# A planner that shares one DMA pipe, and four weight loads that wait for input tiles

## The chip, the cores and the metric

The kernel runs on the 8 cores of one Trainium2 chip. Every core takes one of the 8 batch rows and runs the same program; the cores do not talk to each other. The metric is device time in microseconds of the slowest core. Before the change the median is 786.73 us (two runs, 784.94 and 788.52).

## The reference

One layer of a streaming encoder, per batch row with 2048 tokens of 1024 channels:

```
h    = rms_norm(x, norm_pre)
proj = h @ w_in                       # 1024 x 5648: qA fA iA gA | qB kB vB gB aB | zA zB
branch A: HGRN2 recurrence  (4 heads of 128): q = silu(qA), forget gate from sigmoid(fA), k = 1 - forget, v = iA
branch B: gated linear attention (4 heads, dk 64, dv 128): gate from a rank-16 projection of aB
o_a  = head_rms_norm(o_a) * silu(gA);  o_b likewise with gB     # both chunkwise, chunk 64, carried state
y    = sigmoid(zA) * (o_a @ w_branch_a) + sigmoid(zB) * (o_b @ w_branch_b)
x    = x + rms_norm(y @ w_out, norm_post)
out  = x + sigmoid(x @ w_ple_gate) * rms_norm(p @ w_ple, norm_ple)
```

## The kernel before

All work is written as a list of operations (`P.add`), each with an engine, a cost and the names of what it reads and writes. An operation depends on the last writer of each name it reads; one that writes a name depends on that name's last writer and on everything that has read it since (`add`). A planner, `schedule`, then fixes one order per engine. It is a greedy list scheduler: among all operations whose dependencies are placed, it takes the one that can start earliest by its own cost figures, ties going to the longer remaining path. On ACT it adds 1.3 us to the start of an operation that would change the activation table set ("tanh", "ln", "sig"). The engines then run their lists in order, with semaphore waits for each dependency; a DMA's dependants wait for its landing. An order is executed as planned, also where a cost figure was off: what stands at the head of an engine's list holds up all that stands behind it.

A DMA has two costs in the plan: the time that its issue takes on SP or POOL (`occ`) and its latency (`lat`, 2 us plus bytes at 200 GB/s). In the plan before, every DMA has this latency to itself, however many others are under way.

The stages, in program order:

- **Phase 0** (lines 465 to 508). Sixteen tiles of x, 128 tokens each (512 KB), go from HBM into three buffers xs0 to xs2 (SP queue). ACT squares and sums a tile (L487), takes Ln and Exp for the inverse root (L490, L493), DVE scales it to bf16 (L496), TensorE transposes it in 8 pieces (L503), DVE copies it into hT (L506). Four tiles make one quarter of hT: hT0 to hT3. A later x tile is loaded into a buffer once L487 and L496 have read the earlier one.
- The four column groups of w_in for branch A (q, f, v, g: `wa_load` 0 to 3; 2 MB of float32 each, cast to 1 MB of bf16 on the way) are loaded through the POOL queue into bufX, called alongside x tiles 0 to 3, with no dependency.
- **Branch A**, then **branch B** (`gla_branch`). `prep(s)` makes q and k of 512 tokens: per block of 128 channels two products of 8 matmuls (L428 in the trace, the helper `mm_acc`; banks 0 and 1), Tanh of both (L574 for q, L576 for f), Ln (L578), a scan on DVE (L589), two Exp (L593, L596), and products on DVE (L606, L609, L612). `tile(t)` takes 128 tokens: v and g products (bank 2; L639, L643 on ACT), k transposed (L652), scores (L670), outputs (L681, L697), state updates (L707, L719, L725), norm and gate (L730 to L743), transposed result (L750, L753). Branch A has 4 blocks per quarter, branch B 2.
- The weights of branch B are loaded when phase 0 has released its buffers (the memset L768 on POOL, then four POOL DMAs); those of the z gates are loaded during branch B.
- A barrier, then **C1**: w_a and w_b come through two staging buffers and are scaled (L415 on POOL, L419 on DVE), w_out and others are loaded at the same time; the z products, branch products and their gated sum. A barrier, then **C2**: per 128 tokens the output projection, norm, residual, gate product and the store; w_g is loaded at its start through POOL. C2 begins with x and p tiles on SP; L886 sums squares, L894 on POOL takes the inverse root, L915 casts p, L902 adds the residual, the gate product is L950 (also shown as L428).

All DMA issues stand under line 399 in the trace.

Of the kernel before, what the change touches and what calls it, by code (L numbers as in the profile page):

```python
# [23 lines left out]

class Op:
    __slots__ = ("idx", "eng", "fn", "reads", "writes", "raw", "oth", "need_inc",
                 "dma_key", "dma_cnt", "inc_cnt", "cost", "lat", "tset", "deps", "prio", "line", "start", "bind")


def c_pe(cols):  # L30
# [15 lines left out]
class Prog:  # L46
# [19 lines left out]
    def add(self, eng, fn, reads=(), writes=(), dma_key=None, force=False, cost=0.3, lat=None, tset=None):  # L66
        if self.max_ops is not None and len(self.ops) >= self.max_ops and not force:
            return None
        op = Op()
# [11 lines left out]
        op.cost = cost  # L81
        op.lat = cost if lat is None else lat
        op.tset = tset
        raw, oth = set(), set()
        for r in op.reads:
            if r in self.last_writer:
# [48 lines left out]
    def schedule(self):  # L135
# [18 lines left out]
            return order  # L154
        finish = [0.0] * n
        free = {e: 0.0 for e in ENGS}
        cur_tset = [None]
        ready = {e: [] for e in ENGS}
        for op in ops:
# [3 lines left out]
        while left:  # L163
            best = None
            for e in ENGS:
                for op in ready[e]:
                    r = 0.0
                    rb = None
                    for d in op.deps:
                        f = finish[d] + (0.0 if (ops[d].eng == e and ops[d].dma_key is None) else 0.15)  # L170
                        if f > r:
                            r = f
                            rb = d
                    s = max(free[e], r)
                    op.bind = rb if r >= free[e] else -1
                    if e == "act" and op.tset is not None and cur_tset[0] is not None and cur_tset[0] != op.tset:
                        s += TSWITCH
                    key = (s, -op.prio, op.idx)
                    if best is None or key < best[0]:
                        best = (key, op)  # L180
            (s, _, _), op = best
            e = op.eng
            ready[e].remove(op)
            if e == "act" and op.tset is not None:
                cur_tset[0] = op.tset
            if op.bind == -1:
                op.bind = ("eng", order[e][-1].idx if order[e] else None)
            else:
                op.bind = ("dep", op.bind)
            op.start = s  # L190
            free[e] = s + op.cost
            finish[op.idx] = s + op.lat
            order[e].append(op)
            left -= 1
            for sidx in succ[op.idx]:
                ndeps[sidx] -= 1
                if ndeps[sidx] == 0:
                    ready[ops[sidx].eng].append(ops[sidx])
# [107 lines left out]
def build_nc(debug=False, max_ops=None, do_schedule=True):  # L306
# [36 lines left out]
    P = Prog()  # L343
    P.max_ops = max_ops
    P.do_schedule = do_schedule
    with contextlib.ExitStack() as st:
# [46 lines left out]
        def dma(dst, src, key=None, reads=(), writes=(), q="sp", nbytes=65536):  # L393
            if key is None:
                ukey[0] += 1
                key = "u%d" % ukey[0]
            lat = 2.0 + nbytes * 128 / 200e3
            occ = 0.15 if q == "sp" else 0.8
            P.add(q, lambda e: e.dma_start(out=dst, in_=src), reads=reads, writes=writes, dma_key=key,
                  cost=occ, lat=lat)  # L400

        stage_ctr = [0]

# [66 lines left out]
        dma(gpre_bc, gpre_d.partition_broadcast(128).rearrange("p a b -> p (a b)"), writes=["gpre_bc"], nbytes=4096)  # L470
        ph0_res = ["gpre_bc", "junk0"]

        def wa_load(grp):
            c0_ = grp * 512
            dma(bufX[:, :, c0_:c0_ + 512], win_v[:, :, c0_:c0_ + 512], writes=["bufX_%d" % grp], q="pool",
                nbytes=8 * 1024)

        for t in range(NT):
            sl3 = t % 3
# [2 lines left out]
            ph0_res += [xr, hr, sr + "a", sr + "b", sr + "c"]  # L482
            tpb = bankb(6 + sl).rearrange("p (k c) -> p k c", k=8)
            dma(xs[sl3], x_d[t * 128:(t + 1) * 128, :], xr, writes=[xr], nbytes=4096)
            if t < 4:
                wa_load(t)
            P.add("act", lambda e, sl=sl, sl3=sl3: e.activation(out=junk0, in_=xs[sl3], func=AF.Square,  # L487
                                                               accum_out=st0[sl][:, 0:1]),
                  reads=[xr], writes=["junk0", sr + "a"], cost=c_act(D, acc=True))
# [547 lines left out]
```

How the kernel before makes its waits and increments, by code:

```python
        def run(engname, eng):  # L221
            waited = {}
            for op in order[engname]:
                for d in prog._sync_deps(op):
                    if d.dma_key is not None:
                        sem, val, k = key_sem[d.dma_key], 16 * d.dma_cnt, "d_" + d.dma_key
                    else:
                        sem, val, k = eng_sem[d.eng], d.inc_cnt, "s_" + d.eng
                    if waited.get(k, 0) >= val:
                        continue
                    waited[k] = val
                    eng.wait_ge(sem, val)
                if op.fn is None:
                    continue
                ins = op.fn(eng)
                if op.dma_key is not None:
                    ins.then_inc(key_sem[op.dma_key], 16)
                elif op.need_inc:
                    ins.then_inc(eng_sem[op.eng], 1)
```

## Time and profile before

| | |
|---|---|
| median of the runs | 786.73 us |
| the profiled execution's own time | 786.63 us |
| its span (slowest core, core 3) | 785.0 us |
| spans of the other cores | 771.3 to 780.3 us |
| TensorE busy | 633.1 us (81%) |
| VectorE / ScalarE / GpSimd busy | 404.7 / 368.4 / 261.0 us |
| mean granted TensorE clock, core 3 | 0.934 |

The span runs from the first to the last instruction of the core; 1.6 us of the time lie outside it. A busy TensorE counts matmuls that are under way, at whatever clock was granted. Idle time of an engine matters only where the other engines wait for it. All rows below are of core 3.

### The profile page before, as it was taken

What the parts mean: (1) busy time and instruction counts of PE and PEld (TensorE: products, weight loads), DVE (VectorE), ACT (ScalarE), POOL (GpSimd) and SP (SyncE); (2) the same over time, 40 slices, a digit from 0 to 9 for tenths busy, and PEclk for the clock granted to TensorE, in tenths of its full rate; (3) what the DMA queues carried; (4) which work ended last, traced back from release to release, by engine and by line L of the source; (5) the groups of instructions that cost most, each with busy time, mean ns of one, the idle gap of its engine ahead of it and who ended that gap; (6) DMA issues with size and microseconds to landing.
All of it is one profiled execution on the core that took longest, in us unless ns stands there. A gap on an engine that the chain in (4) does not pass through costs nothing.

```text
span 785.0 us, 12662 instructions; the slowest of 8 cores (771.3 to 785.0 us)
## 1 busy us (share of the span) xinstructions
PE 633.1 (81%) x3560; PEld 298.9 (38%) x3560; DVE 404.7 (52%) x739; ACT 368.4 (47%) x881; POOL 261.0 (33%) x272
## 2 busy tenths in 40 slices
PE   0357798897898799899866399999996888888884
PEld 0124353453343354354422144444442333433331
DVE  0438685687754564575421222222221577777674
ACT  2457676776654736484520122222222555555552
POOL 3000253263456423444540322222223433333231
PEclk9969798998999999999979699999999899999997
DMA  8983390000441700000029500000004633333331
GB/s 174 198 200 117 43 122 1 2 2 1 55 55 14 96 2 1 1 2 1 2 72 205 126 1 1 1 1 1 0 1 96 144 103 115 121 121 108 109 107 55
DMA packets 28820, 50.51 MB, mean 64 GB/s; under 512 B 3264, under 2 KB 20816, under 8 KB 28752
## 3 DMA queue, kind: packets, MB, share of 16 engines
q0 software_dynamic: 17088, 16.33, 15.4%
q1 hardware_dynamic: 11664, 33.37, 13.4%
q8 instruction: 31, 0.51, 0.3%
q14 instruction: 37, 0.30, 0.1%
HBM read 57.63 MB, written 8.39 MB: 84 GB/s over the span
## 4 chain that ended last, share of the span: by engine, by line
PE 58%; DMA 13%; ACT 9%; DVE 8%; issue 7%; POOL 3%; DVEq 0%; ACTq 0%; SPq 0%; POOLq 0%
PE bank L428 51%; DMA arena<-w_in 6%; DVE arena L955 3%; DMA arena<-w_a 2%; DMA arena<-w_b 2%; PE bank L707 2%; PE bank L697 2%; DMA arena<-p 2%; ACT arena L730 1%; DVE arena L944 1%; PE bank L681 1%; PE bank L750 1%; ACT arena L930 1%; DVE arena L645 1%; DVE arena L589 1%
## 5 line engine op out<-in xcount | busy, mean ns | idle before, releaser
L428 PE MATMUL bank<-arena 128*128 128x512 bf16 (+1 forms) x2280 | 545.4, 395 | 69.8 <-DVE arena L419 17.8
L428 PEld LDWEIGHTS bank<-arena 128*128 128x128 bf16 (+1 forms) x2280 | 221.7, 101 | 350.7 <-issue 126.7
L725 POOL TENSOR_TENSOR arena<-arena 128x512 bf16<-128x512 f32 (+1 forms) x64 | 54.2, 847 | 113.1 <-DVE arena L719 58.1
L841 ACT ACTIVATE arena<-bank 128x512 f32<-128x512 f32 x32 | 19.1, 597 | 131.8 <-POOL arena L849 124.2
L849 POOL TENSOR_TENSOR arena<-arena 128x512 bf16<-128x512 f32 x32 | 40.4, 1264 | 114.5 <-DVE arena L847 114.5
L719 DVE SCALAR_TENSOR_TENSOR arena<-arena,bank 128x128 f32<-128x128 f32 x192 | 56.5, 341 | 39.5 <-PE bank L707 38.1
L845 DVE TENSOR_TENSOR arena<-arena,bank 128x512 f32<-128x512 f32 x32 | 22.0, 687 | 105.3 <-PE bank L428 104.4
L743 POOL TENSOR_TENSOR arena<-arena 128x512 bf16<-128x512 f32 x32 | 43.6, 1362 | 22.3 <-DVE arena L739 19.8
L503 PE MATMUL bank<-arena 128*128 128x128 bf16 x128 | 13.1, 269 | 39.4 <-DVE arena L496 34.8
L902 POOL TENSOR_TENSOR arena<-arena 128x1024 f32<-128x1024 f32 x16 | 38.6, 2412 | 18.5 <-DVE arena L898 9.3
L736 POOL TENSOR_TENSOR arena<-arena 128x4 f32<-128x4 f32 x32 | 32.3, 1010 | 25.8 <-DVE arena L733 25.5
L955 DVE TENSOR_TENSOR arena<-arena 128x512 f32<-128x512 f32 x32 | 37.2, 1165 | 6.9 <-ACT arena L952 6.8
L730 ACT ACTIVATE arena<-bank 128x128 bf16<-128x128 f32 x128 | 33.6, 279 | 13.1 <-PE bank L697 12.7
L639 ACT ACTIVATE arena<-bank 128x512 bf16<-128x512 f32 x32 | 19.1, 597 | 40.2 <-PE bank L428 36.6
L589 DVE TENSOR_TENSOR_SCAN arena<-arena 128x512 f32<-128x512 f32 x24 | 32.0, 1355 | 11.6 <-ACT arena L578 7.8
L952 ACT ACTIVATE arena<-bank 128x512 f32<-128x512 f32 x32 | 19.1, 597 | 39.6 <-PE bank L428 37.4
L959 DVE TENSOR_TENSOR arena<-arena 128x512 f32<-128x512 f32 x32 | 33.9, 1062 | 3.5 <-DVE arena L955 0.5
L707 PE MATMUL bank<-arena 64*128 64x128 bf16 x256 | 25.4, 220 | 12.5 <-DVE arena L719 9.7
L886 ACT ACTIVATE arena<-bank 128x512 bf16<-128x512 f32 x32 | 18.9, 591 | 25.2 <-PE bank L428 24.8
L673 DVE TENSOR_TENSOR arena<-bank,arena 128x512 bf16<-128x512 f32 x32 | 22.0, 687 | 15.6 <-PE bank L681 11.8
L643 ACT ACTIVATE arena<-bank 128x512 f32<-128x512 f32 x32 | 19.1, 596 | 22.4 <-PE bank L428 22.3
L496 DVE SCALAR_TENSOR_TENSOR arena<-arena 128x1024 bf16<-128x1024 f32 x16 | 20.1, 1279 | 16.4 <-ACT arena L493 16.0
(98 smaller groups left out, 713.8 us busy)
## 6 DMA issues: line engine op xcount, KB each, us to landing
arena<-x SPq DMA_DIRECT2D x32, 512.0 KB, 4.4
arena<-w_in POOLq DMA_DIRECT2D x11, 1024.0 KB, 16.5
out<-arena SPq DMA_DIRECT2D x16, 512.0 KB, 2.9
arena<-w_a SPq DMA_DIRECT2D x4, 512.0 KB, 9.3
arena<-w_out POOLq DMA_DIRECT2D x2, 1024.0 KB, 27.3
arena<-w_b SPq DMA_DIRECT2D x4, 512.0 KB, 8.0
arena<-w_g POOLq DMA_DIRECT2D x2, 1024.0 KB, 17.6
arena<-p SPq DMA_DIRECT2D x16, 128.0 KB, 3.2
```

The source lines that it names most:

```text
L428: ins = e.matmul(out, lhsT=l, rhs=r, start=(i == 0), stop=(i == n - 1))
L589: P.add("dve", lambda e, t3=t3, t4=t4: e.tensor_tensor_scan(out=t4, data0=mask01, data1=t3, initial=0.0, op0=ALU.mult, op1=ALU.add), reads ...
L707: ins = e.matmul(pp[:, blk, :], lhsT=kt[pr, h, :], rhs=vbf[pr, h * 128:(h + 1) * 128], start=first, stop=last)
L719: e.scalar_tensor_tensor(out=T_cur[:, blk, :], in0=T_prev[:, blk, :], scalar=ecp[:, blk, pcol:pcol + 1], in1=pp[:, blk, :], op0=ALU.mult, ...
L725: P.add("pool", lambda e, ebc=ebc, Sb_nxt=Sb_nxt, T_cur=T_cur: e.tensor_tensor(out=Sb_nxt[:, 0:nblk, :], in0=T_cur[:, 0:nblk, :], in1=ebc, ...
L730: P.add("act", lambda e, h=h: e.activation(out=junk4[:, h, :], in_=op_[:, h, :], func=AF.Square, accum_out=st4[:, h:h + 1]), reads=["bank5 ...
L736: P.add("pool", lambda e: e.tensor_tensor(out=st4[:, 8:12], in0=st4[:, 4:8], in1=nhalf[:, 0:4], op=ALU.pow), reads=[rst + "b", "nhalf"], w ...
L743: P.add("pool", lambda e: e.tensor_tensor(out=onb, in0=on1.rearrange("p h c -> p (h c)"), in1=G, op=ALU.mult), reads=["on1", rG], writes=[ ...
L849: P.add("pool", lambda e, fb=fb, tok=tok, ta=ta, tb=tb: e.tensor_tensor(out=ypT[:, fb, tok], in0=ta, in1=tb, op=ALU.add), reads=[rta, rtb] ...
L902: P.add("pool", lambda e, sl=sl: e.tensor_tensor(out=xsC[sl], in0=xsC[sl], in1=yo[sl], op=ALU.add), reads=[xr, yr + "h0", yr + "h1"], writ ...
L955: P.add("dve", lambda e, hs=hs, sl=sl: e.tensor_tensor(out=en[sl][:, hs], in0=tgC[sl][:, hs], in1=en[sl][:, hs], op=ALU.mult), reads=["tgC ...
L959: P.add("dve", lambda e, hs=hs, sl=sl: e.tensor_tensor(out=yo[sl][:, hs], in0=en[sl][:, hs], in1=xsC[sl][:, hs], op=ALU.add), reads=["en%d ...
```

## The change

Three things are changed. The planner gets a model of one shared DMA pipe: a DMA with a byte count starts 1.5 us after its issue or when the pipe is free, whichever is later, takes its bytes at 260 GB/s, and is finished 0.5 us later. The issue costs in the plan go from 0.15 to 0.45 us on SP and from 0.8 to 1.1 us on POOL. And `wa_load` gets read names: groups 0 and 1 are added at x tile 2 and read xs0, xs1 and xs2; groups 2 and 3 are added at x tile 4 and read hT0. Priorities still come from the old latencies. No computing instruction is added or removed.

```diff
             op.start = s
             free[e] = s + op.cost
-            finish[op.idx] = s + op.lat
+            if op.dma_key is not None and op.dbytes:
+                t0 = max(s + 1.5, dma_busy[0])
+                dma_busy[0] = t0 + op.dbytes / 260e3
+                finish[op.idx] = dma_busy[0] + 0.5
+            else:
+                finish[op.idx] = s + op.lat
...
             lat = 2.0 + nbytes * 128 / 200e3
-            occ = 0.15 if q == "sp" else 0.8
-            P.add(q, lambda e: e.dma_start(out=dst, in_=src), reads=reads, writes=writes, dma_key=key,
-                  cost=occ, lat=lat)
+            occ = 0.45 if q == "sp" else 1.1
+            o_ = P.add(q, lambda e: e.dma_start(out=dst, in_=src), reads=reads, writes=writes, dma_key=key,
+                       cost=occ, lat=lat)
+            if o_ is not None:
+                nel = 1
+                for s_ in src.shape:
+                    nel *= s_
+                o_.dbytes = max(nel * 4, 16384)
...
-        def wa_load(grp):
+        def wa_load(grp, reads=()):
             c0_ = grp * 512
-            dma(bufX[:, :, c0_:c0_ + 512], win_v[:, :, c0_:c0_ + 512], writes=["bufX_%d" % grp], q="pool",
-                nbytes=8 * 1024)
+            dma(bufX[:, :, c0_:c0_ + 512], win_v[:, :, c0_:c0_ + 512], reads=reads, writes=["bufX_%d" % grp],
+                q="pool", nbytes=8 * 1024)
...
             dma(xs[sl3], x_d[t * 128:(t + 1) * 128, :], xr, writes=[xr], nbytes=4096)
-            if t < 4:
-                wa_load(t)
+            if t == 2:
+                wa_load(0, reads=["xs0", "xs1", "xs2"])
+                wa_load(1, reads=["xs0", "xs1", "xs2"])
+            if t == 4:
+                wa_load(2, reads=["hT0"])
+                wa_load(3, reads=["hT0"])
```

## Rows read from the trace of the kernel before

**Rows 1.** Chain of work that ended last: start us, us, what.

```profile
4.96 49.38 DMA arena<-w_in
...
443.57 151.59 PE bank L428 x688
```

**Rows 2.** Busy time by stretch: us, busy (instructions) of each engine, PEclk, DMA share, GB/s.

```profile
37.00:55.00 18.00, 9.05 (x50) 4.43 (x51) 7.76 (x8) 8.11 (x20) 0.00 (x0) 0.77 0.91 191
...
100.00:120.00 20.00, 17.28 (x136) 9.15 (x134) 17.39 (x37) 15.20 (x43) 12.56 (x11) 0.96 0.86 109
120.00:140.00 20.00, 19.42 (x93) 8.62 (x93) 10.44 (x21) 12.13 (x25) 5.12 (x5) 0.87 0.00 1
...
200.00:240.00 40.00, 32.37 (x209) 16.15 (x208) 29.03 (x61) 24.34 (x55) 21.70 (x20) 0.93 0.40 54
...
320.00:360.00 40.00, 39.97 (x259) 19.62 (x258) 23.68 (x50) 22.60 (x68) 14.65 (x18) 0.96 0.01 2
```

**Rows 3.** Timeline, 31 to 92 us: start, us, engine, line, idle before and its releaser.

```profile
31.76 1.06 ACT L487 ACTIVATE arena<-arena 128x1024 bf16<-128x1024 f32 x1 [8.01 <-DMA arena<-x]
...
33.69 1.28 DVE L496 SCALAR_TENSOR_TENSOR arena<-arena 128x1024 bf16<-128x1024 f32 x1 [5.14 <-ACT arena L493]
...
36.24 0.69 DVE L506 COPY arena<-bank 128x1024 bf16<-128x1024 bf16 x1 [1.26 <-PE bank L503]
...
37.07 3.27 PE L428 MATMUL bank<-arena 128*128 128x512 bf16 x8 [0.94 <-DVE arena L506]
...
40.18 0.61 PE L503 MATMUL bank<-arena 128*128 128x128 bf16 x8
...
54.58 3.57 PE L428 MATMUL bank<-arena 128*128 128x512 bf16 x8 [6.73 <-DMA arena<-w_in]
...
55.58 0.20 ACT L493 ACTIVATE arena<-arena 128x1 f32<-128x1 f32 x1
55.80 1.28 ACT L576 ACT_TABLE_LOAD   x1
...
57.09 0.60 ACT L576 ACTIVATE arena<-bank 128x512 f32<-128x512 f32 x1
...
92.02 0.38 PE L652 MATMUL bank<-arena 128*128 128x128 bf16 x4 [1.57 <-DVE arena L612]
```

**Rows 4.** ACT by line, 36 to 140 us: count, busy us, mean ns, idle before.

```profile
L487 ACT ACTIVATE arena<-arena 128x1024 bf16<-128x1024 f32 x11 | 11.6, 1054 | 13.3 <-DMA arena<-x 13.2
...
L576 ACT ACTIVATE arena<-bank 128x512 f32<-128x512 f32 x9 | 5.4, 597 | 4.3 <-PE bank L428 3.1 <-DVE arena L606 1.1
L578 ACT ACTIVATE arena<-arena 128x512 f32<-128x512 f32 x7 | 5.4, 805 | 0.0
...
L596 ACT ACTIVATE arena<-arena 128x512 f32<-128x512 f32 x7 | 5.0, 714 | 2.0 <-DVE arena L589 2.0
L593 ACT ACTIVATE arena<-arena 128x512 f32<-128x512 f32 x7 | 4.3, 621 | 0.0
```

**Rows 5.** DMA issues on POOL, 85 to 120 us (branch B's weights): issue, time to landing.

```profile
L399 POOL DMA_DIRECT2D arena<-w_in x4: 893/908/930, 91.2 to 93.9; - x4
...
DMA to landing us min/median/max: 10.0/18.9/22.0
```

**Rows 6.** x loads on SP, 20 to 60 us: time to landing.

```profile
DMA to landing us min/median/max: 3.9/8.3/11.1
```

**Rows 7.** Issues in 0 to 60 us: KB each, median us to landing.

```profile
arena<-w_in POOLq DMA_DIRECT2D x4, 1024.0 KB, 33.0
```

**Rows 8.** Timeline, start of C2.

```profile
607.88 0.58 POOL L894 TENSOR_TENSOR arena<-arena 128x1 f32<-128x1 f32 x1
...
618.32 7.07 PE L428 MATMUL bank<-arena 128*128 128x512 bf16 x32 [0.20 <-ACT arena L913]
```

**Rows 9.** w_g issued on POOL at the start of C2: issue, time to landing.

```profile
L399 POOL DMA_DIRECT2D arena<-w_g x2: 892/925/958, 598.2 to 599.1; - x2
...
DMA to landing us min/median/max: 15.3/17.6/20.0
```

More of the change, by code:

```diff
@@ L26 @@
     __slots__ = ("idx", "eng", "fn", "reads", "writes", "raw", "oth", "need_inc",
-                 "dma_key", "dma_cnt", "inc_cnt", "cost", "lat", "tset", "deps", "prio", "line", "start", "bind")
+                 "dma_key", "dma_cnt", "inc_cnt", "cost", "lat", "tset", "deps", "prio", "line", "start", "bind", "dbytes")
 def c_pe(cols):
@@ L83, in add @@
         op.tset = tset
+        op.dbytes = 0
         raw, oth = set(), set()
@@ L156, in schedule @@
         free = {e: 0.0 for e in ENGS}
+        dma_busy = [0.0]
         cur_tset = [None]
```

## The prediction

> **What bounds the kernel now.** I read the chain of waits first. Its longest piece by far that is not TensorE work is the load of w_in: 49 us, ending at 54.3 us [rows 1]. The first half of phase 0 is thus a wait for DMA, and the stretches say the same: from 37 to 55 us the DMA engines are busy for 0.91 of the time and TensorE for 9 of 18 us; from 100 to 140 us TensorE works 36.7 of 40 us [rows 2]. So what can be won lies before about 92 us.
>
> The timeline shows how that time is lost, and it is not bytes alone. x tile 3 is in at 31.8 us, hT0 complete at 36.9, and the first product of `prep(0)`, block 0, runs at 37.07. Its Tanh runs at 57.09, some 17 us after the product is done [rows 3]. In between ACT sits 13.2 us in front of L487 until x tiles land [rows 4], because the plan gave each x tile a latency of its own (4.6 us) and put tiles 6 to 9 ahead of that Tanh; they really took 8.3 us in the median, up to 11.1 [rows 6], since four weight groups shared the DMA engines with them (33 us to landing in the median [rows 7]). On TensorE g of tile 0 stands ahead of blocks 1 to 3 and waits 6.7 us for its weights, to 54.58. Then four blocks must be prepared one pair after the other: the first k transpose, with which the tile work of branch A begins, runs at 92.02 [rows 3], 55 us after hT0.
>
> **The change, part by part.**
>
> *x tiles 0 to 2 and groups 0, 1.* Alone, an x tile lands 3.9 us after issue at best [rows 6]. Weight groups alone: issued 0.9 us apart from 91.2, the first lands after 10.0 us, the third after 22.0 [rows 5], which is 6.9 us for each further 2 MB, so an estimated 1.7 us for each further 0.5 MB. x0 issued at about 1.1, then x1, the gain vector and x2: 5.0 + 3 x 1.7 = 10.1 us. POOL then issues f and q: in at about 20.2 and 27.1.
>
> *x tiles 3 to 5.* The new reads make both weight loads readers of xs0 to xs2. The next writers of these buffers are the loads of x3, x4, x5; by the kernel's own rule they now wait on SP until both groups have landed. Behind that wait stand all later x loads. x3: 27.1 + 3.9 = 31.0, against 31.8 before. hT0 then follows as before, 5.2 us later [rows 3]: 36.2 against 36.9. I price this part at zero. Bounds: 10 us lost if the second group came as late as those under traffic (33.0 us after issue [rows 7]; I leave that end to the range, since nothing else is then under way on the DMA), 1 us won.
>
> *Groups 2 and 3* (v, g) wait for hT0: issued about 36.5, in at 46.5 and 53.4 alone; x6 to x9 pass through beside them, 4 x 1.7, so g is in at up to 60, some 6 us later than before. The cover is `prep(0)`: v is wanted first in the tile work and g only in the gating at its end, and the first k transpose comes out below at 70. Should the cover be gone (g ahead of blocks 2 or 3 in TensorE's list), it costs the 6 us.
>
> *The order on ACT and TensorE.* In the new plan groups and x tiles stand in one line, so x tiles after 7 are expected behind v and g, and there is nothing for ACT to do but `prep(0)`. Its block 0 is done on TensorE at 40.3 as before; its Tanh follows at once rather than at 57.09. From there ACT has, per block, two Tanh, one Ln, two Exp: 0.60 + 0.60 + 0.81 + 0.71 + 0.62 = 3.3 us [rows 4], four blocks 13.4 us; x6 to x9, each from the square to the scale on DVE 1.9 us (31.76 to 33.69 [rows 3]), 7.7 us; table loads at 1.3 us [rows 3], six of them, 7.8 us. Sum 29 us if ACT is never idle: first k transpose at 70, **22 us earlier** than 92.02. Ends: 28 if only two loads are paid, 12 if as much waiting as before remains.
>
> *What is given back.* At 92 us before, all sixteen x tiles were through; at 70 after, six are left. They cost ACT 6 x 1.9 = 11.6 us, DVE 6 x (1.28 + 0.69) = 11.8, TensorE 6 x 0.61 = 3.7 [rows 3]. From 100 to 140 us TensorE is busy for 92% of the time, ACT and DVE for 68 to 70% [rows 2]. I charge TensorE's part in full and a quarter of ACT's: **7 us**, ends 4 and 12. TensorE's head start in products is about equal: v and g of two tiles and some of quarter 1 on both sides.
>
> *The rest of branches A and B* is ordered anew by the greedy planner, with the same operations. Neither side is favoured; as a bound, a 40 us stretch has between 0 and 7.6 us of idle TensorE [rows 2], and a shift of one such stretch either way is 8 us. Value 0. Branch B's weights still wait for the end of phase 0, about 90 us; they took 22 us [rows 5], and branch A lies over them. The z groups have all of branch B.
>
> *C1.* POOL and SP issue the same loads in the same order at the barrier, whatever the plan expects of them. The stall before the 151.59 us run of products at 443.57 [rows 1] stays: 0.
>
> *C2.* L894 of the first tile ran at 607.88, behind two casts of p on POOL [rows 8]. In the new plan p is expected after w_g's first half, so L894 and the products of the second tile go ahead of the casts. What is late next is w_g: issued at 598.2 and 599.1, in after 15.3 and 20.0 us [rows 9], at 619.1, while the gate products began at 618.32 [rows 8]. The first tile gains nothing; the second has its output product behind it sooner. Value **3 us**, ends 0 and 5.5.
>
> *Issue costs* of 0.45 and 1.1 us are plan figures only; in the trace nothing is added. 0.
>
> Sum: -22 + 7 - 3 = -18 us on the span of 785.0, so 767.0; with the 1.6 us around it 768.6, **769 us**. The profiled execution (786.63) and the median (786.73) are the same number for this purpose. Its own range, from the ends of the main terms and the reordering: 760 to 778.
>
> **The rivals.**
>
> *Given back later.* The tile work starts 22 us earlier, but with v and g late, six x tiles and quarter 1 all at once, ACT and DVE run full from 70 to 110 us and branch A is no further at 140 us than before. For it: TensorE already worked 36.7 us in those 40 us, so most of a lead can only be kept as TensorE work done before 100, and weights of tiles come later than before. Against it: TensorE stands half idle before 55 us and ACT more than half (8.1 of 18 us [rows 2]). Price: 5 us of gain left, C2 included, 782; range 779 to 790.
>
> *Table loads.* The Ln and Exp of an x tile need another table set than a block's Tanh. If the new order puts each of the ten tiles x6 to x15 between Tanh groups, each costs two loads beside those already there: 20 x 1.3 = 26 us on ACT in the stretch where ACT sets the pace. It decides from the 14th extra load on (18 / 1.3). At twenty: 769 + 26 = 795, slower than before; range 790 to 806. For it: the plan weighs a change of set only as 1.3 us of start time, and x tiles spaced out by the shared pipe come one at a time. Against it: ACT is idle part of that time, and before only about one load per pair of blocks was paid. In the trace a switch costs its 1.28 us and no more: Exp ends at 55.78, the load runs from 55.80, Tanh starts at 57.09 [rows 3]. The Trainium skill (ScalarE: Activation LUTs, What ACT_TABLE_LOAD costs) has a further drain of about 1.38 us with every switch, some 2.66 in all, and would make of the twenty 53 us and 822; the trace does not agree, so I keep 1.3.
>
> *More than forecast.* The lead is kept whole (4 us given back), blocks need fewer loads, and C2 gives its 5.5: -24 to -30, 755 to 761.
>
> *The change does not do what it says.* The weights are put behind x0 to x2, but x3 to x5 behind the weights. That is priced above; it turns into a loss only if q lands much after 27 us.
>
> **How the numbers follow.** Forecast 0.55, given back later 0.24, table loads 0.11, more than forecast 0.10. A measurement of this kernel can tell about 2% from no change: below 771.0 is faster, above 802.5 slower. The forecast lies below 771 in a little over half of its range (0.31), all of the larger gain too (0.10): faster 0.41. Beyond 802.5 lies a third of the table loads and a little for a reordering that goes wrong: 0.05. The same: 0.54. The range leaves out the better half of the larger gain and most of the table loads above 790: 757 to 790. Cases of a gain hold most of it; the likeliest's own is 760 to 778.
>
> **What would show it.** x3 landing near 31 us, and a wait on SP for the f and q groups ahead of it; f and q in by 27, v and g between 46 and 60; Tanh of block 0 near 41 rather than 57; the first L652 near 70 rather than 92, with x tiles 10 to 15 still to come; barriers of branch B and C1 about 15 us earlier; L894 ahead of L915 at the start of C2; C1 as long as before. I am wrong if hT0 is complete after 40 us, if there are more than a dozen table loads before the first L652, or if L652 comes early and the barrier after branch B does not.

## The result, and the profile after

The changed kernel takes 799.67 us (median) where the kernel before takes 784.83 us on the same chip: **1.9% slower**, ratio 1.0191 (95% interval 1.0159 to 1.0223). The forecast, 769 us, was a gain. The profiled execution took 798.48 us, its slowest core (core 6) 795.7 us. Below, "L440" is the line that was L428 before, "L504" was L487, "L513" L496, "L520" L503, "L523" L506, "L593" L576, "L656" L639, "L669" L652, "L903" to "L980" stand 17 lines later than before, DMA issues are L406.

The windows of the changed kernel (stretch, its length, busy time and instructions of PE, PEld, DVE, ACT, POOL, then the granted clock, DMA share, GB/s), beside [rows 2]; the second block is the kernel before, in two stretches that [rows 2] leaves out:

```profile
37.00:55.00 18.00, 10.87 (x64) 5.46 (x64) 10.62 (x15) 11.54 (x20) 1.75 (x2) 0.98 1.01 210
55.00:70.00 15.00, 13.45 (x48) 5.19 (x48) 3.61 (x4) 6.77 (x12) 0.00 (x0) 0.80 0.38 56
70.00:90.00 20.00, 7.07 (x56) 5.41 (x56) 16.35 (x21) 15.11 (x35) 0.00 (x0) 0.53 0.43 131
100.00:120.00 20.00, 16.91 (x135) 9.18 (x134) 17.17 (x38) 16.19 (x38) 10.03 (x9) 0.98 0.84 103
120.00:140.00 20.00, 20.00 (x108) 9.34 (x107) 12.15 (x27) 12.02 (x32) 8.01 (x7) 0.94 0.00 1
```
```profile
55.00:70.00 15.00, 15.00 (x85) 7.83 (x84) 8.40 (x11) 11.72 (x24) 0.00 (x0) 0.82 0.39 110
70.00:90.00 20.00, 13.22 (x74) 6.53 (x72) 15.91 (x21) 14.88 (x29) 0.00 (x0) 0.83 0.24 77
```

The stretch to 55 us did fill up, as forecast: TensorE 10.9 us where [rows 2] has 9.1, ACT 11.5 where it was 8.1. The time is lost in the third line: from 70 to 90 us TensorE is busy for 7 us at a clock of 0.53, where it was 13 us at 0.83, while ACT and VectorE work for 15 and 16 us in both kernels. The timeline of the same core shows on what (start, length, engine, line, idle before and its releaser), beside [rows 3]:

```profile
32.11 1.06 ACT L504 ACTIVATE arena<-arena 128x1024 bf16<-128x1024 f32 x1 [9.94 <-DMA arena<-x]
...
38.00 3.15 PE L440 MATMUL bank<-arena 128*128 128x512 bf16 x8
...
43.42 1.28 ACT L593 ACT_TABLE_LOAD   x1
44.72 0.60 ACT L593 ACTIVATE arena<-bank 128x512 f32<-128x512 f32 x1
...
55.19 13.45 PE L440 MATMUL bank<-arena 128*128 128x512 bf16 x48 [6.12 <-DMA arena<-w_in]
...
58.86 0.60 ACT L656 ACTIVATE arena<-bank 128x512 bf16<-128x512 f32 x1 [7.41 <-PE bank L440]
...
68.27 1.04 ACT L504 ACTIVATE arena<-arena 128x1024 bf16<-128x1024 f32 x1
...
71.62 1.01 PE L520 MATMUL bank<-arena 128*128 128x128 bf16 x8 [2.98 <-DVE arena L513]
...
85.98 1.06 ACT L504 ACTIVATE arena<-arena 128x1024 bf16<-128x1024 f32 x1 [0.72 <-DMA arena<-x]
...
89.62 0.59 ACT L593 ACTIVATE arena<-bank 128x512 f32<-128x512 f32 x1
...
90.95 9.15 PE L440 MATMUL bank<-arena 128*128 128x512 bf16 x32
...
99.94 0.39 PE L669 MATMUL bank<-arena 128*128 128x128 bf16 x4
```

x tile 3, the first product and the first Tanh (44.72 instead of 57.09; forecast near 41) come nearly as forecast. Then v of tile 0 stands on TensorE ahead of blocks 2 and 3, and the line waits for its weights until 55.19; ACT waits 7.4 us with it. From 68.27 to 87 us ACT handles eight x tiles in a row, and TensorE has nothing but their transposes. Block 3's Tanh comes behind the last of them (89.62), four products follow, and the first k transpose is at 99.94: 8 us later than before, not 22 earlier.

The loads, issues of 0 to 60 us (KB each, median us to landing), beside [rows 6, 7]:

```profile
arena<-x SPq DMA_DIRECT2D x11, 512.0 KB, 5.3
arena<-w_in POOLq DMA_DIRECT2D x4, 1024.0 KB, 16.6
```

A weight load takes half as long from its issue, but v and g are issued at 38 and 39 us and not at 4 and 5, and so come later: on these cores v lands at 55.1 us instead of 42.4, g at 61.5 instead of 54.3.

**All runs in one table.** "Gates" are the new read names, by which the weight loads wait for x tiles. The barrier after branch B is read on POOL, C2 from the next barrier to the last; "tile 0" is the end of the first tile of branch A, "gap" the time from the end of tile 3 to the end of tile 4 (each read at the start of ACT's L770, before L753, the last operation of a tile). All are medians over the eight cores of the profiled execution, in us. C2 in brackets is of an execution over 1.5% longer than the fastest of its kernel, and is not compared with the others. "List of A" names the kernel whose order of branch A is used. Each ratio is to the kernel before on the same chip.

| run | gates | list of A | list of C2 | ratio (95%) | tile 0 | gap | barrier | C2 |
|---|---|---|---|---|---|---|---|---|
| before | no | before | before | 1 | 108.1 | 23.2 | 402.1 | 183.8 |
| after | yes | after | after | 1.0191 (1.016-1.022) | 115.0 | 23.0 | 407.3 | 188.6 |
| e1 | no | its own | after | 1.0083 (1.002-1.014) | 114.2 | 33.8 | 404.3 | 186.0 |
| e2 | yes | e2 | before | 0.9894 (0.985-0.994) | 114.7 | 12.1 | 391.9 | 186.4 |
| e3 | yes | after | before | 1.0117 (1.009-1.015) | 116.7 | 23.0 | 408.7 | 187.8 |
| e7 | yes | its own | two pipes | 1.0059 (1.002-1.010) | 117.9 | 33.8 | 408.6 | 179.3 |
| f1 | no | before | after | 1.0046 (1.001-1.008) | 106.0 | 23.2 | 400.3 | 185.1 |
| f2 | yes | after, moved | after | 1.0107 (1.001-1.020) | 114.6 | 23.0 | 407.2 | (185.9) |
| f3 | yes | its own | after | 1.0183 (1.015-1.022) | 118.1 | 13.8 | 409.9 | 191.2 |
| f4 | yes | e2 | two pipes | 0.9838 (0.979-0.989) | 112.7 | 12.1 | 390.6 | 180.8 |
| g1 | yes | after, moved | after | 1.0152 (1.007-1.024) | 119.3 | 23.2 | 412.5 | 185.3 |
| g2 | yes | after | own latency | 1.0154 (1.009-1.022) | 117.4 | 23.0 | 410.3 | 186.5 |
| s1 | yes | after + e2 | after | 1.0093 (1.005-1.014) | 123.3 | 12.1 | 400.7 | 185.7 |
| s2 | yes | e2 + after | after | 1.0146 (1.006-1.024) | 116.1 | 23.3 | 408.2 | (187.0) |
| h1 | yes | before | before | 1.0120 (1.007-1.017) | 115.6 | 23.2 | 407.8 | 184.4 |
| h2 | no | e2 | before | 0.9813 (0.975-0.987) | 109.6 | 12.1 | 387.4 | 185.0 |
| h3 | yes | before + e2 | two pipes | 1.0067 (1.003-1.011) | 129.3 | 12.1 | 406.1 | 181.6 |
| i1 | no | e2 | two pipes | 0.9846 (0.978-0.991) | 110.8 | 12.1 | 389.0 | (185.6) |
| i2 | no | after | after | 1.0101 (1.004-1.016) | 108.1 | 23.0 | 399.9 | 189.8 |

Runs with the same list of A and the same gates repeat tile 0 and the barrier within about 3 us (106.0 and 108.1, 400.3 and 402.1; 115.0 to 117.4, 407.3 to 410.3), so smaller differences are not read.

### The profile page after: what moved, and what is told of

It is laid out like the page before. It is cut to its first block, busy times and chain, and to the rows that moved or that the text cites. A ratio compares the mean times of both kernels' runs of the same rounds, so it can differ in the third digit from the quotient of the medians.

```text
span 795.7 us, 12639 instructions; the slowest of 8 cores (781.6 to 795.7 us)
## 1 busy us (share of the span) xinstructions
PE 640.7 (81%) x3560; PEld 300.6 (38%) x3560; DVE 393.9 (49%) x739; ACT 372.0 (47%) x884; POOL 265.3 (33%) x272
## 3 DMA queue, kind: packets, MB, share of 16 engines
q0 software_dynamic: 17088, 16.33, 14.8%
## 4 chain that ended last, share of the span: by engine, by line
PE 60%; DMA 14%; DVE 9%; ACT 7%; issue 5%; POOL 3%; DVEq 0%; SPq 0%; ACTq 0%; POOLq 0%
PE bank L440 52%; DMA arena<-w_in 4%; DMA out<-arena 3%; DMA arena<-w_a 2%; DVE arena L972 2%; PE bank L714 2%; DMA arena<-x 2%; DMA arena<-w_b 2%; PE bank L724 2%; ACT arena L747 1%; DVE arena L915 1%; PE bank L698 1%; POOL arena L919 1%; DVE arena L513 1%; PE bank L767 1%
## 5 line engine op out<-in xcount | busy, mean ns | idle before, releaser
L440 PE MATMUL bank<-arena 128*128 128x512 bf16 (+1 forms) x2280 | 546.2, 397 | 56.5 <-DVE arena L431 16.4
L440 PEld LDWEIGHTS bank<-arena 128*128 128x128 bf16 (+1 forms) x2280 | 222.3, 101 | 342.6 <-issue 119.2
L520 PE MATMUL bank<-arena 128*128 128x128 bf16 x128 | 15.0, 289 | 48.6 <-DVE arena L513 47.5
L760 POOL TENSOR_TENSOR arena<-arena 128x512 bf16<-128x512 f32 x32 | 42.7, 1334 | 23.3 <-DVE arena L756 20.3
L753 POOL TENSOR_TENSOR arena<-arena 128x4 f32<-128x4 f32 x32 | 32.3, 1010 | 31.1 <-DVE arena L750 30.8
L972 DVE TENSOR_TENSOR arena<-arena 128x512 f32<-128x512 f32 x32 | 36.3, 1138 | 12.2 <-ACT arena L969 12.2
L656 ACT ACTIVATE arena<-bank 128x512 bf16<-128x512 f32 x32 | 19.1, 596 | 49.0 <-PE bank L440 41.4
L969 ACT ACTIVATE arena<-bank 128x512 f32<-128x512 f32 x32 | 19.1, 597 | 41.2 <-PE bank L440 38.9
L903 ACT ACTIVATE arena<-bank 128x512 bf16<-128x512 f32 x32 | 18.9, 592 | 40.0 <-PE bank L440 37.6
L915 DVE SCALAR_TENSOR_TENSOR arena<-bank,arena 128x512 f32<-128x512 f32 x32 | 22.5, 745 | 27.0 <-DMA out<-arena 24.5
L513 DVE SCALAR_TENSOR_TENSOR arena<-arena 128x1024 bf16<-128x1024 f32 x16 | 20.2, 1280 | 28.4 <-ACT arena L510 15.0
L520 PEld LDWEIGHTS bank<-arena 128*128 128x128 bf16 x128 | 11.5, 129 | 52.5 <-issue 52.3
## 6 DMA issues: line engine op xcount, KB each, us to landing
arena<-w_g POOLq DMA_DIRECT2D x2, 1024.0 KB, 14.8
```

Of the source, the lines that this page charges most:

```text
L440: ins = e.matmul(out, lhsT=l, rhs=r, start=(i == 0), stop=(i == n - 1))
L753: P.add("pool", lambda e: e.tensor_tensor(out=st4[:, 8:12], in0=st4[:, 4:8], in1=nhalf[:, 0:4], op=ALU.pow), reads=[rst + "b", "nhalf"], w ...
L760: P.add("pool", lambda e: e.tensor_tensor(out=onb, in0=on1.rearrange("p h c -> p (h c)"), in1=G, op=ALU.mult), reads=["on1", rG], writes=[ ...
L915: P.add("dve", lambda e, hf=hf, hs=hs, sl=sl, sC=sC: e.scalar_tensor_tensor(out=yo[sl][:, hs], in0=bankf(4 + hf), scalar=sC[:, 4:5], in1=g ...
L972: P.add("dve", lambda e, hs=hs, sl=sl: e.tensor_tensor(out=en[sl][:, hs], in0=tgC[sl][:, hs], in1=en[sl][:, hs], op=ALU.mult), reads=["tgC ...
```

## The experiments

**First set: which part loses.** My theory A was that the planner's new order makes the loss, theory B that the late v and g do. e1 is the change without the gates:

```diff
-            if t == 2:
-                wa_load(0, reads=["xs0", "xs1", "xs2"])
...
+            if t < 4:
+                wa_load(t)
```

> Only the shared-pipe model and the issue costs of the plan are kept; the four weight groups are loaded without gates, as before. Theory A (the loss in branches A and B comes from the order that the model gives: x tiles that are in early stand late in ACT's list, and block 3's Tanh behind the last of them): the barrier after branch B at 404 us or later (median of the cores; 402 before, 407 changed), C2 at 189 us as in the changed kernel, total 792 to 802. Theory B (the loss there comes from the gates, v and g landing 13 and 7 us later): barrier at 402 as before, C2 at 189, total 788 to 790.

Measured 1.0083, a time between the two forecasts, with the barrier at the edge of theory A's (404.3). e2 is the kernel before with the gates and the old planner figures:

```diff
-            if t < 4:
-                wa_load(t)
+            if t == 2:
+                wa_load(0, reads=["xs0", "xs1", "xs2"])
...
```

> Only the gates of the weight loads are kept; the plan has its old latencies and issue costs. Theory A: the x stream ends near 80 us rather than 90, the first k transpose of tile work within 3 us of the 91 before, barrier after branch B at 400 to 404, C2 at 184 us, total 780 to 787. Theory B: barrier at 407 as in the changed kernel, C2 at 184, total 789 to 793.

Measured 0.9894, barrier 391.9. I took this as the end of theory B. That was wrong, as h1 shows below: the gates are also edges of the planner's graph, so e2 had a new order of branch A as well.

e3 is the changed kernel with the old latencies in C2, e7 a model with one pipe for each issuing queue:

```diff
-            if op.dma_key is not None and op.dbytes:
+            if op.dma_key is not None and op.dbytes and op.idx < dict(self.marks)["C1_done"]:
```
```diff
-        dma_busy = [0.0]
+        dma_busy = {"sp": 0.0, "pool": 0.0}
```

> The changed kernel, but from the second barrier on (stage C2) the plan uses the old latencies; the issue costs in the plan stay. Theory A and B alike, if C2's 5 us come from the model's order there: C2 back to 184 us (median of the cores; 189 changed), barriers before it as in the changed kernel (407, 597), total 793 to 796. Rival (C2's loss is the issue costs, or is not of the plan): C2 at 188 to 190, total 799.

> The changed kernel, but the model has one pipe for the loads issued on SP and one for those on POOL, so that in the plan x tiles no longer stand behind v and g. Theory A: x tile 8 is handled some 15 us earlier, tile work of branch A begins 5 us or more earlier than the 97 to 100 of the changed kernel, barrier after branch B at 400 to 404, total 2 to 7 us less than the changed kernel's. Theory B: the gates are unchanged, so tile work and barrier stay as in the changed kernel (407), total within 2 us of it.

Measured 1.0117 and 1.0059. By the time, the order of C2 under one pipe thus makes some 0.7% (1.0191 less 1.0117); C2's own length, 187.8 us, did not go back to 184. With the order of two pipes C2 took 179.3 us. The first k transpose does not set the end of B: e1 and e7 had it at 90.1 and 92.5 us, earlier than after's 99.5, with barriers of 404.3 and 408.6. That part of theory A fell.

**Second set: repairs.** f1 puts the one-pipe model into the kernel before, for C2 alone, f4 a model of two pipes in the same place into e2:

```diff
+            if op.dma_key is not None and op.dbytes and op.idx >= dict(self.marks)["C1_done"]:
```

> The kernel before with the new cost model (shared transfers, issue costs) only in stage C2: the lists of branches A, B and C1 are those of the kernel before, those of C2 are the changed kernel's. Theory 'two losses' (one in the order of branch A, one in the order of C2): C2 takes about 188 us instead of 184, stages before it stay (barrier after B at 402 us), time +4 to +6 us, ratio 1.005 to 1.008. Rival 'C2 costs only when branch A comes late' (C2 follows from what stands before it): C2 at 184, ratio 1.000. Rival of my prediction (the new order in C2 gains 3 us): ratio 0.996.

Measured 1.0046, C2 185.1: a loss, just below the theory's range. f2 moves x tiles 8 to 10 ahead of tile 0 in the lists:

```diff
+        pull("act", x(8, 9, 10), ("A", "tile", 0))
+        pull("pe", x(8, 9), ("A", "tile", 0))
...
```

> The changed kernel with its lists altered by hand in one place: the operations of x tiles 8 to 10 (square, Ln, Exp on ACT, scale and copies on VectorE, transposes of 8 and 9 on TensorE) stand ahead of tile 0's v product, so they run when the tiles land (46 to 56 us) instead of at 68 to 77. Theory 'x tiles are late in the lists': last x transpose moves from 91 to 80-86 us and first k transpose from 99.5 to about 90; if the late start of the tile work is what the end of branch A costs, the barrier after B falls from 407 to 400-403 and the time by 4 to 7 us, ratio 1.010 to 1.014. Rival 'the wait lies later, at the Ln of the second quarter's block 3 (about 127 to 142 us)': the first tiles end earlier, but tile 4 still ends near 163 us, the barrier stays at 405 to 407, ratio 1.017 to 1.019.

The first k transpose stayed at 99.0 and the barrier at 407.2: x8 to x10 were not the hold-up. The ratio itself is unclear. f3 lets the plan list a quarter's first Tanh only behind the Ln of the quarter before:

```diff
+                    if o.tag == ("A", "prep", t[2] - 1, 3) and o.tset == "ln":
+                        op.deps = sorted(set(op.deps) | {o.idx})
```

> The changed kernel with one more condition in the planner alone, for branch A: the Tanhs of a quarter's block 0 may only be listed after the Ln of the quarter before, block 3. Nothing waits more on the chip. Theory 'the planner starves the Ln behind a run of Tanh-set operations (about 127 to 142 us in the trace)': that Ln runs 8 to 14 us earlier, tile 4 ends at about 150 to 155 instead of 163, the barrier after B falls by 3 to 8 us to 399-404, ratio 1.008 to 1.015. Rival 'tile 4 is late because the x tiles and the first k transpose are late': tile 4 stays within 3 us of 163 and the ratio at 1.017 to 1.020.

The gap fell from 23.0 to 13.8 us, but the next tiles came later and the barrier did not fall (409.9). f4, e2's gates and order with the C2 order of two pipes:

> The gates of the change (v and g behind hT0, f and q behind x0 to x2) with the order of the kernel before in A, B and C1, and in C2 the order from a model with one pipe for each of the two issuing queues. Parts add up, if each works in its own stage: gates alone gave 0.989 of the time before (barrier after B at 392 instead of 402), the C2 order took 179 instead of 184 us in the run with two pipes: ratio 0.980 to 0.986, 769 to 774 us where before gives 785. If the C2 gain of the two-pipe run came from what stood before it, C2 stays at 184 to 186 and the ratio is 0.988 to 0.992.

Measured 0.9838, faster than both kernels.

**Third set.** g1 moves block 3 of the first quarter ahead of x tile 11 by hand:

```diff
+        put("act", lambda o: o in g0 or (o in a and o.tset == "tanh"), X(11))
+        put("act", lambda o: o in a and o.tset == "ln", X(12))
...
```

> The changed kernel with its lists altered by hand in one place: the Tanhs of block 3 of the first quarter and of tile 0's g stand ahead of x tile 11 on ACT instead of behind x tile 15, block 3's Ln and Exp and its VectorE steps between x tiles 11 and 13, and on TensorE the next quarter's first products, v of tile 1 and tile 0's transposes between the transposes of x tiles 11 to 15. All that follows keeps its order. Theory 'ten x tiles in a row keep ACT from the Tanhs, so the banks stay full and TensorE stands': from 70 to 90 us TensorE delivers 8 to 12 us of full-clock work instead of 4.5, the first k transpose comes at 84 to 90 instead of 99.5, and since the later lists are the same the barrier after B falls by 5 to 9 us to 398-402; ratio 1.008 to 1.013. Rival 'the loss of the first 100 us is taken up by later waits anyway': 70 to 90 us fills up, but the barrier stays at 405 to 408 and the ratio at 1.016 to 1.020.

A miss for both: the x tiles now ran later (their last transpose ended at 100.7 us instead of 90.9, medians of the cores), tile 0 ended 4 us later (119.3) and the barrier came 5 us later (412.5). What it does show is that a delay of tile 0 is carried to the barrier. g2 gives x, p and the stores a latency of their own in C2:

```diff
-            if o_ is not None:
+            if o_ is not None and not str(key).startswith(("psb", "xsC", "out")):
```

> The changed kernel, A, B and C1 as they are, but in C2 the planner gives the loads of x and p and the stores a latency of their own again; only w_g stays in the shared pipe, so p is no longer expected behind w_g. Theory 'C2 is slower because the plan puts p behind w_g, though p lands first': C2 falls from 188.6 to 180-184 us, ratio 1.008 to 1.013 (like 179 to 181 us under the model with two pipes). Rival 'any new list of C2 behind this branch A costs the same' (C2 with the old list behind this branch A took 187.8): C2 at 187 to 189, ratio 1.017 to 1.020.

C2 186.5, ratio 1.0154 (1.009 to 1.022): between the two and not told from either, so it stays open whether the plan's p behind w_g makes the loss.

**Fourth set: head or tail of branch A.** Both splices write the lists out:

```diff
         order = self.schedule()
+        for e in LISTS:
+            order[e] = [self.ops[i] for i in LISTS[e]]
```

> The changed kernel with its lists of branch A spliced by hand. Head (phase 0 and the four blocks of the first quarter) in the order and places of the changed kernel; all else of branch A in the order of the run that had the gates alone; B, C1 and C2 as in the changed kernel. The two lists differ by 15 us at the barrier after B (407 against 392). Theory 'the loss is in the tail' (how the blocks of the next quarter stand to the tiles, 100 to 200 us): barrier at 390 to 397, tile 4 within 13 us of tile 3 instead of 23, ratio 0.994 to 1.004 with this C2. Rival 'the loss is in the head' (x tiles and first quarter): barrier at 404 to 409, ratio 1.014 to 1.020.

> The opposite splice: head of branch A from the run with the gates alone, tail in the order of the changed kernel, B, C1 and C2 as in the changed kernel. Theory 'the loss is in the tail': barrier at 403 to 410, gap of 20 to 23 us between tiles 3 and 4, ratio 1.013 to 1.022. Rival 'the loss is in the head': barrier at 390 to 397, ratio 0.994 to 1.004. If both splices come out between, head and tail each cost a part.

Gap and barrier go with the tail: 12.1 and 400.7 in s1 (ratio 1.0093), 23.3 and 408.2 in s2. But s1 stays 9 us above e2 (391.9), as its tile 0 ends 9 us later (123.3 against 114.7).

**Fifth set: gates and order parted.** The same lines of code, with whole lists of another kernel: h1 is e2 (the gates) with every list of before; h2 is the kernel before (no gates) with the lists of e2; i2 is the kernel before with the lists of after.

> Only the gates: the weight groups f and q wait for x tiles 0 to 2, v and g for hT0, as in the changed kernel, but every engine keeps exactly the list of the kernel before (the run called gates alone had a new order in branch A as well). This parts what the gates do to the transfers from what the planner made of them. Theory 'the gates are a small cost, the gain of the gates-alone run came from its new list': g of tile 0, which stands ahead of blocks 1 to 3 on TensorE, comes 6 us later, the first k transpose at 92-98 us, barrier after B at 402 to 409, ratio 1.000 to 1.010. Rival 'the gates themselves gain' (x tiles come earlier): barrier at 389 to 397, ratio 0.985 to 0.995.

> The opposite: no gates at all, transfers as in the kernel before, but every engine has the list of the gates-alone run. Theory 'the list makes the gain': barrier after B at 385 to 394 us, ratio 0.983 to 0.992. Rival 'without the gates the list gains nothing': barrier at 399 to 404, ratio 0.996 to 1.003.

> Every list as in the changed kernel, but the weight loads not delayed: all four groups are issued at the start as in the kernel before. Theory 'the gates cost about 1% by themselves, whatever the list': barrier after B at 397 to 402 instead of 407, ratio 1.006 to 1.012. Rival 'with the changed lists, which want v and g late, the gates cost nothing': barrier at 405 to 409, ratio 1.016 to 1.021. The lists of the changed kernel would then alone make its loss.

The pairs with the same lists, the last of them i1 and f4, which have e2's list of A and the C2 order of two pipes:

| list of A | tile 0, no gates / gates | barrier, no gates / gates | ratio, no gates / gates |
|---|---|---|---|
| before | 108.1 / 115.6 | 402.1 / 407.8 | 1 / 1.0120 |
| after | 108.1 / 115.0 | 399.9 / 407.3 | 1.0101 / 1.0191 |
| e2 | 109.6 / 114.7 | 387.4 / 391.9 | 0.9813 / 0.9894 |
| e2, C2 of two pipes | 110.8 / 112.7 | 389.0 / 390.6 | 0.9846 / 0.9838 |

With the lists of before and after the gates cost some 7 us at tile 0 and 6 to 7 at the barrier, about 1% of the time. With e2's list the price is smaller: 5.1 and 4.5 us in one pair, 1.9 and 1.6 in the other, which has no difference in the whole time; there a cost is not shown. The planner's new order of branch A, taken alone, is worth nothing (tile 0 at 108.1 with either list, the barrier 2.2 us apart); i2's 1.0% stands behind that barrier (C2 189.8 us). The gain of e2 was its list, whose tail halves the gap, and it is there without the gates too.

Nor do the changed lists alone leave TensorE standing from 70 to 90 us as it stood in the changed kernel (i2, its slowest core, 5):

```profile
70.00:90.00 20.00, 13.12 (x70) 7.03 (x68) 12.11 (x17) 13.64 (x27) 3.61 (x5) 0.62 0.50 108
```

h1's timeline shows the gates at work (its slowest core, 2; L550 is the DMA issue, L579 the products, L807 the k transposes, L661 the copy that completes hT0), against the same products in [rows 3] and v's in the kernel before, the second block:

```profile
14.39 1.78 POOL L550 DMA_DIRECT2D arena<-w_in  x2 [12.03 <-DMA arena<-x]
...
42.69 3.57 PE L579 MATMUL bank<-arena 128*128 128x512 bf16 x8 [0.94 <-DVE arena L661]
...
43.09 1.75 POOL L550 DMA_DIRECT2D arena<-w_in  x2 [26.92 <-DVE arena L661]
...
60.22 3.57 PE L579 MATMUL bank<-arena 128*128 128x512 bf16 x8 [11.01 <-DMA arena<-w_in]
...
65.36 1.89 PE L579 MATMUL bank<-arena 128*128 128x512 bf16 x8 [1.01 <-DMA arena<-w_in]
...
100.63 0.38 PE L807 MATMUL bank<-arena 128*128 128x128 bf16 x4 [0.92 <-DVE arena L757]
```
```profile
42.80 1.89 PE L428 MATMUL bank<-arena 128*128 128x512 bf16 x8
```

POOL issues f and q at 14.4 us where it issued all four groups from 2.3; v and g follow at 43. The first product starts 5.6 us later than in [rows 3] on this core (41.2 against 37.3 us as a median). In the list v stands ahead of g and g ahead of blocks 1 to 3. v, which ran at 42.80 without a wait, now waits 11.01 us and runs at 60.22; g, which ran at 54.58, runs at 65.36, 10.8 us later; the first k transpose comes 8.6 us later. In 60 us the DMA engines moved 9.57 MB, before 11.39.

What the better tail does is seen from 110 to 150 us. The kernel before, then h2 (slowest core of each, columns as above):

```profile
110.00:130.00 20.00, 17.24 (x99) 7.98 (x98) 16.81 (x33) 14.21 (x34) 10.92 (x9) 0.83 0.30 33
130.00:150.00 20.00, 17.04 (x108) 8.51 (x107) 11.26 (x22) 13.94 (x23) 2.37 (x4) 1.00 0.01 2
```
```profile
110.00:130.00 20.00, 19.60 (x122) 9.18 (x121) 16.85 (x39) 15.85 (x39) 11.36 (x10) 1.00 0.53 72
130.00:150.00 20.00, 19.54 (x148) 10.27 (x147) 16.88 (x43) 15.61 (x38) 12.88 (x11) 1.00 0.01 1
```

39.1 us busy at full clock against 34.3, 17.24 of them at 0.83. On core 0 h2 finishes the last block of the second quarter at 128 us, 6 us before tile 3 ends (134); before had it at 137, 5 us after tile 3 (132). Tile 4 ends at 146 and at 155.

**Last: putting the better parts together.** By the same means, h3 has the gates, before's head and e2's tail; i1 is h2 with the C2 order of two pipes.

> A version put together from what gained: gates; head of branch A (phase 0, first quarter) in the order of the kernel before; the rest of branch A in the order of the gates-alone run; C2 in the order of the model with two pipes. If head and tail add up as in the two splices (the old tail of the gates-alone run 7 to 16 us better, C2 4 to 5 us better): barrier at 386 to 392, C2 at 179 to 181, ratio 0.977 to 0.985. If the later g holds up this head: barrier at 393 to 400, ratio 0.986 to 0.994.

> The better version that the runs point to: no gates, A, B and C1 with the lists of the gates-alone run (which without the gates took 0.981 of the time before), C2 with the list from the model with two pipes. Theory 'lists act stage by stage': barrier after B at 387 us, C2 at 179 to 181 us, ratio 0.973 to 0.979. Rival 'C2 follows from what stands before it': C2 at 184 to 185, ratio 0.980 to 0.984.

h3 is a miss (1.0067): the spliced head came out late, first k transpose 112.2, tile 0 129.3; why is not shown. i1 gives 0.9846, no better than h2's 0.9813. The order of two pipes made C2 shorter in three runs (179.3 to 181.6 us, against 183.8 to 187.8 in five with the order of before), but not in the one execution seen of i1 (185.6, in brackets above), and in the whole time of i1 and f4 it cannot be told from nothing. **The fastest measured is h2: 0.9813 (0.9754 to 0.9873)**; f4 and i1 cannot be told from it.

## Why the prediction was wrong, step by step

**x tiles 0 to 5, groups f and q (priced at 0).** About right. On core 6 f and q landed at 21.7 and 28.2 us, forecast 20.2 and 27.1; x3 at 32.0, forecast 31.0. As a median of the cores the first product starts 1.9 us later than before (39.2 against 37.3), within the bounds of the step.

**v and g, "the cover is prep(0)" (priced at 0, or 6 if the cover is gone).** This failed. They landed at 55.1 and 61.5 us (forecast 46.5 to 60), and the cover was not there: v stands ahead of blocks 2 and 3 on TensorE, as the wait to 55.19 shows. The step reckoned only with g, some 6 us later than before; v came 12.7 us later (42.4 before). The pairs with the lists of before and after measure 7.5 and 6.9 us at tile 0: about the other bound of the step. The rest of A and B, with the same list and work, passes it on.

**The order on ACT and TensorE (priced at -22).** This is the step that had the sign. It took ACT as never idle until block 3, with x tiles after 7 behind. In the changed kernel ACT stood 7.4 us for v, and by its list eight x tiles went ahead of block 3's Tanh, and four products ahead of the first k transpose. The sum had the durations right (Tanh 0.60, Ln 0.81, table load 1.28 in both traces) and the order wrong. It was not read off the planner, but argued from what the planner ought to do. Net of the +7 given back, -15 was forecast; i2 against before, which differ in the lists alone, has 0 at tile 0 and -2.2 at the barrier. As no lead came about, nothing could be given back, and the rival of that name is not tested.

**The rival of table loads** named a slower end, but with the cause turned around. From 31 us to the first k transpose there were seven loads (before five), where it wanted over thirteen more. The planner kept the x tiles in one run, and the Tanh of block 3 waited behind it. The rival of more than forecast left the 1.6 us outside the span out of its time (757 to 763 with them, not 755 to 761); nothing hangs on it.

**The rest of A and B (0, +-8)** held for the change itself, as its lists from tile 4 on are those of before. But the bound of 8 us on what a list can do was too small: e2's is worth 16 us at the barrier with the gates (h1 407.8, e2 391.9), 15 without.

**C1 (priced at 0)** held: 189.7 us against 190.2 (medians of the cores).

**C2 (priced at -3).** Wrong sign. The changed kernel's start of C2, beside [rows 8]:

```profile
599.80 1.86 POOL L406 DMA_DIRECT2D arena<-w_g  x2 [0.55 <-POOL arena L395]
...
606.16 0.58 POOL L911 TENSOR_TENSOR arena<-arena 128x1 f32<-128x1 f32 x1 [4.50 <-DVE arena L908]
...
617.02 0.39 POOL L932 CAST arena<-arena 128x256 bf16<-128x256 f32 x1
...
630.15 0.34 SPq L406 DMA_DIRECT2D out<-arena  x1
...
635.77 0.34 SPq L406 DMA_DIRECT2D out<-arena  x1
...
654.36 0.34 SPq L406 DMA_DIRECT2D out<-arena  x1
...
659.34 0.34 SPq L406 DMA_DIRECT2D out<-arena  x1
```

L911 (before L894) does go ahead of the casts, 6.4 us after w_g's issue instead of 9.7. But p's cast, at 604.73 in the kernel before, is now at 617.02, though p, issued on SP from 600.2, lands 4.8 us after its issue and w_g only 14.8 after (medians, issues of 595 to 640 us):

```profile
arena<-w_g POOLq DMA_DIRECT2D x2, 1024.0 KB, 14.8
arena<-p SPq DMA_DIRECT2D x10, 128.0 KB, 4.8
```

The small transfers, issued on the other queue while w_g was under way, were through first; a plan with one line in order of issue has p behind w_g. The tiles then run in pairs: stores 5.6, 18.6 and 5.0 us apart. In the kernel before they came evenly:

```profile
604.73 0.40 POOL L915 CAST arena<-arena 128x256 bf16<-128x256 f32 x1 [4.70 <-DMA arena<-p]
...
625.88 0.34 SPq L399 DMA_DIRECT2D out<-arena  x1
...
635.60 0.34 SPq L399 DMA_DIRECT2D out<-arena  x1
...
646.53 0.34 SPq L399 DMA_DIRECT2D out<-arena  x1
...
655.94 0.34 SPq L399 DMA_DIRECT2D out<-arena  x1
```

The first store is 2.7 us later from w_g's issue (30.4 against 27.7); from the first to the fourth it is 29.2 us against 30.1, so the pairs cost little by themselves. From the fourth store to the last it is 125.5 us against 122.3 (medians of the cores), where the runs with the order of before have 122.2 to 125.9. The price of the order is 3.6 us in f1 (0.46%) and 5.8 between after and e3 (0.74%). C2's own length is less sharp: 183.8 to 187.8 us in five runs with the order of before, 185.1 to 191.2 in seven with the new one, means 185.5 and 187.4. It goes with the granted clock, whose median over the cores in C2 is 0.94 in after and 0.96 in before; of the five with the order of before, the shortest (before) has 0.96 and the longest (e3) 0.93. Whether the order makes the clock lower, or the clock came lower by itself, is open.

**The sum as measured:** gates +7 at tile 0 (+6 to +7 at the barrier), order of A -2 to 0, C1 0, C2 +4 to +6: +8 to +13 us on the median core, where the last barrier went from 773.6 to 785.6. The slowest core gives the time, and there it is 15.

## What to carry to other kernels

An edge added for the hardware is also an input of the planner: to price it, run it once with every list frozen, and the new list once without the edge. Where engines execute fixed lists, a forecast must be read off those lists, and the head's delay is carried to the next barrier unless a later wait absorbs it. A more detailed model of one resource did not make this greedy planner's order better; the same planner's orders of one branch lie 16 us apart at the barrier (e2 and h1), so it pays to time several.

## What the runs showed of the hardware that was not expected

A load that was issued later landed faster from its issue but not earlier: in the changed kernel 16.6 us instead of 33.0 for w_in, yet 10.86 MB instead of 11.39 moved in the first 60 us (h1: 9.57; the slowest core of each). TensorE's work is the same in all kernels: busy time times granted clock up to the barrier after B, summed over ten equal stretches, is 290 to 293 us (medians of the cores), so the barrier is that plus what is lost, 110 us in before, 116 in after, 95 in h2. And where TensorE of the changed kernel had only one x tile's transposes every 1 to 3 us, from 70 to 90 us, its granted clock was 0.53 in the mean, near the lower of its two levels (1.2 and 2.4 GHz), and 0.87 in the 20 us after it.
